# The last expert round by output columns, and the last norm's rows spread by matmuls

## What was changed

The eight down units of the last round are now 512 rows by 512 columns of one expert instead of 128 rows by 2048, so that two units hold all that 512 output columns need. TensorE ends these columns one piece after the other, and scatters piece n - 1 behind piece n. VectorE gates and adds piece by piece. The last round's code on TensorE is therefore written out behind the loop. The two norm rows are loaded to one partition after the first round, and TensorE copies them to all partitions of PSUM, by products with ones, after the last addition; the norm reads them there.

```diff
-MOE_STEPS, MOE_FLUSH_STEPS, MOE_START_STEPS = 1, 12, 3
+MOE_STEPS, MOE_FLUSH_STEPS, MOE_START_STEPS = 1, 8, 3
...
-        row2g, row2b = bias[:, D:2 * D], keyval[:, 2 * KC * P:2 * KC * P + D]
+        row2g, row2b = bias[0:1, D:2 * D], keyval[0:1, 2 * KC * P:2 * KC * P + D]
...
-            def load(j, p, q, freed=None):
+            def load(j, p, q, freed=None, columns=False):
 
                 what, which, quarter = pair_unit(j)
                 slot = slots[pair_slot(j, False)]
-                if what == "down":
+                if what == "down" and columns:
+                    row, f = (p * 2 + which) * DE, slice(quarter * BN, (quarter + 1) * BN)
+                    src = w_down[row:row + DE, f].rearrange("(k p) n -> p k n", p=P)
+                    dst = slot.rearrange("p (k n) -> p k n", n=BN)
+                elif what == "down":
                     off = sp.snap((p * 2 + which) * DE + quarter * P)
                     src = w_down[bass.ds(off, P), :]
                     dst = slot
...
-                load(j, PAIRS - 1, PAIRS - 1)
+                load(j, PAIRS - 1, PAIRS - 1, columns=True)
...
             pair_act(0, first=True)
+            act.wait_ge(pe_freed, PE_BASE + PAIR_UNITS)
+            act.dma_start(row2g, ln2_g[0:1, :]).then_inc(ln_in, 16)
+            act.dma_start(row2b, ln2_b[0:1, :]).then_inc(ln_in, 16)
             with act.Fori(1, PAIRS - 1) as p:
                 pair_act(p)
             pair_act(PAIRS - 1, last=True)
-            act.wait_ge(xn2_ready, 4 * TB)
-            act.dma_start(row2g, ln2_g[0:1, :].partition_broadcast(P)).then_inc(ln_in, 16)
-            act.dma_start(row2b, ln2_b[0:1, :].partition_broadcast(P)).then_inc(ln_in, 16)
...
+            def flush_piece(w, n):
+
+                pe.wait_ge(gated, 4 * w + (n + 1))
+                mm(ps[:, FLUSH_BANKS[n], :], scatter[:, 0:P], y_gated[:, n * BN:(n + 1) * BN],
+                   start=True, stop=True).then_inc(flush_full, 1)
+                mm(ps[:, 2 + n, :], scatter[:, P:2 * P], y_gated[:, n * BN:(n + 1) * BN],
+                   start=True, stop=True).then_inc(flush_full, 1)
...
+                if not last:
+                    for k in range(DE // P):
+                        j = 16 + 2 * k
+                        for e in (0, 1):
...
+                    return
+                for n in range(4):
+                    j = 16 + 2 * n
                     for e in (0, 1):
-                        pe.wait_ge(full[pair_slot(j + e, first)], q * PAIR_FULL + pair_value(j + e, first))
-                    for n in range(4):
-                        if k == 0 and not first:
-                            pe.wait_ge(sum_taken, q * 8 + (n - 3))
+                        pe.wait_ge(full[pair_slot(j + e, False)], q * PAIR_FULL + pair_value(j + e, False))
+                    pe.wait_ge(sum_taken, q * 8 + (n - 3))
+                    for k in range(DE // P):
                         for e in (0, 1):
...
-            def flush_pe(w):
-
-                for n in range(4):
-                    pe.wait_ge(gated, 4 * w + (n + 1))
-                    mm(ps[:, FLUSH_BANKS[n], :], scatter[:, 0:P], y_gated[:, n * BN:(n + 1) * BN],
-                       start=True, stop=True).then_inc(flush_full, 1)
-                    mm(ps[:, 2 + n, :], scatter[:, P:2 * P], y_gated[:, n * BN:(n + 1) * BN],
-                       start=True, stop=True).then_inc(flush_full, 1)
+                            product = mm(ps[e * WIN:(e + 1) * WIN, 2 + n, :],
+                                         hidT[:, k * P + e * WIN:k * P + (e + 1) * WIN],
+                                         slots[pair_slot(j + e, False)][:, k * BN:(k + 1) * BN],
+                                         start=k == 0, stop=k == DE // P - 1)
+                            if k == DE // P - 1:
+                                product.then_inc(pe_freed, 1)
+                    if n:
+                        flush_piece(0, n - 1)
+                flush_piece(0, 3)
 
             pair_pe(0, 0, 0, True)
-            with pe.Fori(1, PAIRS) as p:
+            with pe.Fori(1, PAIRS - 1) as p:
                 pair_pe(p, 0, p)
-            flush_pe(0)
+            pair_pe(PAIRS - 1, 0, PAIRS - 1, last=True)
+            pe.wait_ge(added, 4)
...
+            pe.wait_ge(ln_in, 64)
+            for row, bank in ((row2g, 0), (row2b, 4)):
+                for n in range(4):
+                    last = mm(ps[:, bank + n, :], ones[0:1, :], row[:, n * BN:(n + 1) * BN], start=True, stop=True)
+                    if n % 2:
+                        last.then_inc(rows_spread, 1)
...
+            def flush_dve(w, alpha, first_pass=False):
...
-                for n in range(4):
-                    if n < 3:
-                        dve.wait_ge(y_done, (w + 1) * (PAIRS * 3) + (n - 2))
-                    else:
-                        dve.wait_ge(pe_freed, (w + 1) * (PAIRS * PAIR_UNITS) + PE_BASE)
+                def gate_piece(n):
+
+                    units = 18 + 2 * n if first_pass else PAIR_UNITS
+                    dve.wait_ge(pe_freed, (w + 1) * (PAIRS * PAIR_UNITS) + (PE_BASE - PAIR_UNITS + units))
                     dve.tensor_tensor(y_gated[:, n * BN:(n + 1) * BN], ps[:, 2 + n, :], g2b[:, n * BN:(n + 1) * BN],
                                       ALU.mult).then_inc(gated, 1)
-                for n in range(4):
+
+                def add_piece(n):
+
                     f = slice(n * BN, (n + 1) * BN)
                     for c in range(TB):
                         dve.wait_ge(flush_full, 8 * w + (2 * n + c + 1))
                         bank = 2 + n if c else FLUSH_BANKS[n]
-                        mo(dve.tensor_tensor(tokens[:, c, f], tokens[:, c, f], ps[:, bank, :], ALU.add))
+                        ins = dve.tensor_tensor(tokens[:, c, f], tokens[:, c, f], ps[:, bank, :], ALU.add)
+                        if c == 0:
+                            mo(ins)
+                        else:
+                            ins.then_inc(added, 1)
                     mo.wait()
+                    dve.wait_ge(added, 4 * w + (n + 1))
                     for c in range(TB):
                         dve.bn_stats(stats[:, c, n, :], tokens[:, c, f])
+
+                gate_piece(0)
+                gate_piece(1)
+                add_piece(0)
+                gate_piece(2)
+                add_piece(1)
+                gate_piece(3)
+                add_piece(2)
+                add_piece(3)
...
-            dve.wait_ge(ln_in, 64)
-
             st(dve.memset(free_mark[:, 0:1], 0.0))
             for c in range(TB):
                 variance(c)
             for c in range(TB):
-                st(dve.scalar_tensor_tensor(out=tokens[:, c, :], in0=tokens[:, c, :], scalar=mv[:, c, 0:1], in1=row2g,
-                                            op0=ALU.subtract, op1=ALU.mult))
+                for half in (0, 1):
+                    f = slice(half * 2 * BN, (half + 1) * 2 * BN)
+                    dve.wait_ge(rows_spread, half + 1)
+                    st(dve.scalar_tensor_tensor(out=tokens[:, c, f], in0=tokens[:, c, f], scalar=mv[:, c, 0:1],
+                                                in1=psf[:, f], op0=ALU.subtract, op1=ALU.mult))
                 deviation()
                 st.wait()
                 for part, f in OUT_PARTS:
                     if part == c:
+                        dve.wait_ge(rows_spread, 3 if f.stop <= 2 * BN else 4)
                         dve.scalar_tensor_tensor(out=tokens[:, c, f], in0=tokens[:, c, f], scalar=rstd[:, c:c + 1],
-                                                 in1=row2b[:, f], op0=ALU.mult, op1=ALU.add).then_inc(out_ready, 1)
+                                                 in1=psf[:, D + f.start:D + f.stop], op0=ALU.mult,
+                                                 op1=ALU.add).then_inc(out_ready, 1)
 
```

More of the change, by code:

```diff
@@ L398, in build @@
             sem(n) for n in ("y_copied", "selg_ready", "moe_steps", "fin_steps"))
-        gated, flush_full = sem("gated"), sem("flush_full")
+        gated, flush_full, added, rows_spread = sem("gated"), sem("flush_full"), sem("added"), sem("rows_spread")
         out_ready = sem("out_ready")
@@ L913, in _, with pair_act @@
             sc.preload_act_table_set("sigmoid_and_others")
-            def pair_act(q, first=False, last=False):
+            def pair_act(q, first=False, last=False, skipped=0):
                 act.wait_ge(pe_freed, q * PAIR_UNITS + (PE_BASE + 14))
@@ L925, in pair_act @@
                     if n < 3:
-                        act.wait_ge(y_done, q * 3 + (n + 1))
+                        act.wait_ge(y_done, q * 3 + (n + 1 - skipped))
                     else:
@@ L944, in _ @@
                         with act.Fori(0, PAIRS - 1) as p:
-                            pair_act(w * PAIRS + p)
+                            pair_act(w * PAIRS + p, skipped=3)
                         pair_act(w * PAIRS + (PAIRS - 1), last=True)
@@ L1452, in _, with pair_pe @@
```

(54 more changed lines are left out.)

## The program it belongs to

```python
y = hierarchical_moe(h, ...)      # per token: 2 of 32 experts
#   expert: hid = silu(x @ w_gate[e]) * (x @ w_up[e]);  y = hid @ w_down[e]
#   w_gate, w_up: 2048 x 512;  w_down: 512 x 2048
#   result: sum of the two y, each times its gate weight
x = layer_norm(alpha * x + (1 + g2) * y, ln2_g, ln2_b)   # over the 2048 features
```

## Where the time went without the edit

| what | us |
|---|---|
| the three timed runs | 1536.1, 1532.01, 1539.38 |
| the profiled execution: its own time / span of its trace | 1540.19 / 1538.2 |
| down products of the last round begin / end | 1490.75 / 1512.26 |
| norm rows to 128 partitions: issued; landed after | 1489.79 and 1490.19; 9.2 and 13.8 |
| first norm pass over 2048 columns begins | 1524.51 |
| first token block done, second begins | 1529.36 |
| last VectorE pass ends | 1534.42 |
| busy over the span | PE 95%, VectorE 37%, ScalarE 10% |

### Its profile

The page is one execution under the profiler, slowest core; times in us unless marked ns, Lnnn a source line. Parts: engine busy times, 40 slices in busy tenths (PEclk is TensorE's granted clock), DMA queues, the critical chain, the costliest instruction groups (busy, mean ns, idle before and its releaser), DMA issues.

```text
span 1538.2 us, 17868 instructions
## 1 busy us (share of the span) xinstructions
PE 1462.8 (95%) x6963; PEld 769.9 (50%) x6967; DVE 566.8 (37%) x864; ACT 161.3 (10%) x310; POOL 74.7 (5%) x87
## 2 busy tenths in 40 slices
PE   6899999999999989999999999999999999999994
PEld 3678886788554453434444434434434434434331
DVE  4663657566762471222222222222222212212246
ACT  1001202123320040000000000000000000000000
POOL 6900000000000000000000000000000000000000
PEclk9999999889999999999999999999999999999997
DMA  9999879659767578999999999999999999999992
GB/s 393 420 405 397 306 304 370 243 227 401 295 268 308 222 300 347 387 414 421 422 422 421 422 422 422 422 421 423 422 422 422 421 423 422 422 423 421 423 422 112
DMA packets 81306, 576.10 MB, mean 375 GB/s; under 512 B 10226, under 2 KB 10610, under 8 KB 11378
## 3 DMA queue, kind: packets, MB, share of 16 engines
q1 hardware_dynamic: 78480, 568.36, 90.1%
q10 hardware_dynamic: 2788, 7.21, 1.2%
HBM read 573.18 MB, written 2.10 MB: 374 GB/s over the span
## 4 chain that ended last, share of the span: by engine, by line
PE 76%; DMA 16%; DVE 2%; ACT 1%; issue 0%; SPq 0%; DVEq 0%
PE ps L1498 24%; DMA ring<-in_w_down 15%; PE ps L1025 11%; PE ps L1472 8%; PE ps L1526 7%; PE ps L1355 7%; PE ps L1463 6%; PE ps L1051 4%; PE ps L1190 1%; PE ps L1044 1%; PE ps L1245 1%; DMA ring<-in_w_mod 1%; PE ps L1179 1%; PE ps L1034 0%; PE ps L1187 0%
## 5 line engine op out<-in xcount | busy, mean ns | idle before, releaser
L1498 PE MATMUL ps<-ring,keyval 128*64 128x512 f32 x1384 | 383.6, 594 | 0.0
L1025 PE MATMUL ps<-featT,ring 128*128 128x256 f32 x928 | 216.1, 388 | 5.4 <-DVE featT L1622 3.5
L1498 PEld LDWEIGHTS ps<-ring,keyval 128*64 128x64 f32 x1384 | 120.1, 137 | 200.7 <-issue 197.0
L2150 DVE TENSOR_SCALAR keyval<-ps,cols 128x128 f32<-128x128 f32 x256 | 87.4, 404 | 298.1 <-PE ps L1472 298.1
L1526 PE MATMUL ps<-ring,work 128*64 128x512 f32 x640 | 174.1, 601 | 24.3 <-DMA ring<-in_w_down 24.3
L1025 PEld LDWEIGHTS ps<-featT,ring 128*128 128x128 f32 x928 | 177.5, 194 | 31.9 <-issue 4.9
L2129 DVE TENSOR_TENSOR featT<-featT,ps 128x512 f32<-128x512 f32 x112 | 75.6, 685 | 208.8 <-PE ps L1463 208.8
L1472 PEld LDWEIGHTS ps<-work,queryT 128*128 128x128 f32 x1024 | 124.2, 194 | 36.4 <-issue 35.3
L1472 PE MATMUL ps<-work,queryT 128*128 128x128 f32 x1024 | 127.8, 279 | 1.0 <-DVE work L2138 1.0
L1463 PE MATMUL ps<-keyval,work 128*128 128x512 f32 x240 | 120.0, 612 | 0.0
L1498 PE MATMUL ps<-bias,keyval 128*64 128x512 f32 x264 | 116.9, 595 | 0.0
(11 more groups left out here) (320 smaller groups left out, 1240.3 us busy)
## 6 DMA issues: line engine op xcount, KB each, us to landing
ring<-in_w_gate SPq DMA_DIRECT2D x92, 1024.0 KB, 20.8
ring<-in_w_up SPq DMA_DIRECT2D x81, 1024.0 KB, 22.5
ring<-in_w_down SPq DMA_DIRECT2D x80, 1024.0 KB, 19.2
ring<-in_w_ada SPq DMA_DIRECT2D x64, 1024.0 KB, 7.2
ring<-in_w_in SPq DMA_DIRECT2D x40, 1024.0 KB, 9.8
ring<-in_w_mod SPq DMA_DIRECT2D x32, 1024.0 KB, 13.3
bias<-in_w_down SPq DMA_DIRECT2D x31, 1024.0 KB, 18.5
g1b<-in_w_up SPq DMA_DIRECT2D x30, 1024.0 KB, 22.9
```

The source lines that it names most:

```text
L1025: return mm(ps[:, b, half * SEQ:(half + 1) * SEQ], lhsT, featT[:, k, :], start=first and half == 0, stop=final, skip_group_check=True)
L1498: last = mm(ps[e * WIN:(e + 1) * WIN, m, :], x_pair[:, k, e * WIN:(e + 1) * WIN], slots[pair_slot(j + e, first)][:, kk * BN:(kk + 1) * BN] ...
L2150: ins = dve.tensor_scalar(x_pair[:, k, :], ps[:, 6 + b % 2, (k % 4) * P:(k % 4 + 1) * P], cols[:, 3, k:k + 1], cols[:, 2, k:k + 1], ALU.mu ...
```

## A guess before measuring

The last 50 us were taken as bound by weights arriving, then by down products, flush, statistics and norm. Statistics 3.2 us sooner, less 1.5 and 0.1 in the norm, gave about 1.6 us net: 1534.5 us, range 1529 to 1541.

## Measured

The edit cost 0.65% of the run time.

The changed kernel takes 1544.44 us (median of 17 runs, 1540.39 to 1554.24), the kernel before 1533.77 us (17 runs beside them, 1530.07 to 1544.15). The ratio is 1.0065, with a 95% interval of 1.0049 to 1.0081: 10 us, and between 7.5 and 12.4 us, slower. One run further down, 1563.35 us at a granted clock of 0.937, is of a slower state of the chip, and its kernel's median and ratio leave it out.

The account below looks back on a forecast made before the run.

Parts of the forecast that it names:

- The weights stop binding: Last round: 2 MB of spread norm rows leave the queues, about 5 us of transfer, so the last weights no longer bind.
- VectorE limits the gain, and the clock falls in TensorE's wait: Last round: TensorE waits about 4 us behind VectorE's four full-width passes; clock fall costs 2.2 us; statistics 3.2 us sooner.
- Spreading the rows takes 8 such products, 6.9 us, begun after the last addition: Before the norm: TensorE spreads the rows in 8 products of 0.85 us at full clock, 6.9 us, from 1519.2.
- The norm then takes 1.6 us more for waiting and for its order: Final norm: first token block ends 7.2 us after the statistics instead of 5.7, the second takes 5.2 instead of 5.1.
- The way to a slower kernel that I named: Row spread at half clock after TensorE idles for the last additions: another 6.9 us, ending at 1541.5; slower given 0.09.

## Afterwards

### Why the prediction was wrong

I forecast 1534.5 us, 1.6 us less than the median of the three runs that I had of the kernel before (1536.1), in a range up to 1541, with a chance of 0.09 for slower by over 0.5%; measured were 1544.4 us, against 1533.8 us for the kernel before over 17 runs. The main cause: TensorE began to spread the norm rows 4.25 us behind the last addition, and took 14.02 us for it at half clock, so that the norm took 23.32 us behind its statistics, where it had taken 10.73. The two halves of the change have to be judged apart.

**The weights stop binding: right.** Before, TensorE waited 5.28 us for the last down weights while 2 MB of norm rows shared the transfers. In the changed kernel the trace names no wait for down weights in the last round; one gap of 0.41 us has no releaser. The copies were not all of the wait: with them gone and the down units as before, 1.87 us of it were left.

**VectorE limits the gain, and the clock falls in TensorE's wait: right, size near.** I expected a wait of about 4 us behind VectorE's four passes over the full width, a fall of the clock, and statistics 3.2 us sooner. Measured were 3.24 us, a granted clock of 0.65 and then 0.84 in the 7 us behind it, and 2.7 us. With the pieces by 512 columns alone, the rows being copied by DMA as before, the last stretch, from the first down product of the last round to the last VectorE pass, took 40.54 us instead of 43.67; there the wait was 2.65 us and the clock stayed at 1.00.

**"Spreading the rows takes 8 such products, 6.9 us, begun after the last addition": this step failed, twice.** I took the products' time from scatter products at full clock, and their start from the data alone. Two edits, apart and together, show what each mistake cost: the products moved ahead of TensorE's register load and branch, and the products made to read 128 rows, 127 of them zeros. The time from the last addition to the first product, plus the products:

| | products of one row | products of 128 rows |
|---|---|---|
| behind the register load and the branch | 4.25 + 14.02 = 18.27 | 4.60 + 9.68 = 14.28 |
| ahead of both | 0.05 + 11.01 = 11.06 | 0.05 + 7.14 = 7.19 |

All in us; the upper left is the changed kernel. The late place costs 7.1 to 7.2 us in either column, and reading a single row 3.9 to 4.0 us in either line.

- The start. TensorE first loads a register and branches on whether further passes are needed, and so began 4.25 us behind the last addition, and 0.05 us with the products ahead of both. Which of the load, the branch and the fetching of code behind it takes the time, no run here tells apart.
- The clock, by the place. With the late start TensorE stood idle for 5.84 us, and the clock fell before the first product. Behind only 1.64 us of idle time it was at 1.00 when the products began. That is 3.01 of the 6.88 us between 14.02 and 7.14 (2.54 with the two edits taken in the other order).
- The clock, by the rows. The rest, 3.87 us, comes of reading a single row: at the early place the one-row products began at clock 1.00, and it went down to 0.50 within 4 us, without a gap between them; with 128 rows at the same place it stayed at 1.00. At the changed kernel's own place one-row products never got the clock back in 14 us, and 128-row products did within the first 6. The Trainium skill ("TensorE: Matmul & The Clock Gate", "What's actually happening") says that the clock follows how busy TensorE has been recently. The idle times fit it: the clock had fallen behind 5.84 and 6.18 us of them and stood at 1.00 behind 1.64. The one-row products don't, since TensorE shows as busy for 14 us of 14 and stays at 1.2 GHz. There the measurement decides. The same page of the Trainium skill ("Why this matters for your kernels") says that a product of 32 rows takes as long as one of 128; at full clock these traces agree even for one row, 587 ns against 592 ns, and the 1.06 us of the changed kernel's products are the clock's doing.

**The norm then takes 1.6 us more for waiting and for its order: right, once the rest is gone.** With 128-row products ahead of the register load and the branch it took 12.24 us, against 10.73 us before: 1.5 us, and the kernel's time was that of the kernel before (ratio 0.9999, 0.9971 to 1.0028), its last stretch 42.47 us.

**The way to a slower kernel that I named was half the truth.** It was that TensorE spreads the rows at half clock, after idling for the last additions. Its price of 6.9 us was right (14.02 - 7.14 = 6.88), but its cause only in part: idling for the additions alone, 1.64 us, left the clock at 1.00; it fell in the longer idle time at the load and the branch, and under the one-row products. And it left out the late start.

The sum: the norm took 12.59 us more (23.32 - 10.73). Of that, 6.88 us are the half clock, 4.20 us the late start (4.25 - 0.05), and 1.51 us the spread itself; less the 2.7 us won in the statistics, the last stretch grew by 9.9 us, and the median by 10.7. A second trace of the kernel before has a last stretch 0.9 us longer, and so the growth is 9.0 to 9.9 us.

### What to carry to other kernels

Price a matmul that spreads a row by a product of the same height, or give it zeros to read: a run of one-row products cost TensorE its clock although it was busy all the time. Heights between 1 and 128 rows were not run. Put work that ends the critical path ahead of a register load and a branch where that is right, and count these in microseconds: they cost their own 4.2 us and, by the idle time, some of the clock. Here the early place is right only where no expert has over 64 tokens, since further passes would use the same PSUM banks. And ask of each half of a change what it does without the other: taking the row copies out of the DMA queues alone brought the statistics 5.25 us forward, more than pieces and copies taken out together (2.7 us). Without the pieces TensorE waited 1.87 us for weights and kept its full clock; with them it waited 3.24 us for VectorE, and the clock fell.

### What the runs showed of the hardware

- TensorE's clock fell from 1.00 to 0.50 under one-row products issued without a gap, and did not come back in 14 us of them; 128-row products, 127 of the rows zeros, held it at 1.00 and, behind 6.18 us of idle time, brought it back within 6 us.
- Where a register load and a branch on TensorE stood between the last addition and the next product, they lay 3.95, 4.25 and 4.60 us apart (three traces), and 0.05 us where they did not (two).
- The down units by 512 columns move in 2 KB pieces. The DMA carried 388 GB/s in the stretch from 1485 to 1489.2 us of the changed kernel, against 424 GB/s before in the stretch from 1491 to 1503. The sync engine spent 0.38 us on issuing the first of the eight units and 1.05 to 8.66 us on each of the others, where each took 0.33 to 0.43 us before. The trace shows no wait of TensorE that it puts down to either.
